# Casts of weight chunks moved from VectorE to converting DMAs

## The chip, the cores and the metric

The program runs on the 8 cores of one Trainium2 chip, in two dies of four cores. All cores run the same instructions. The metric is the device time in microseconds (us) of the slowest core. Engines are named PE (TensorE; PEld is its weight load), DVE (VectorE), ACT (ScalarE), POOL or Pool (GpSimd) and SP (SyncE, which here issues DMAs only).

## The reference

One layer of a decoder block over 1024 tokens of width 1024, with 256 memory tokens. The input is normalised and projected by one wide matrix; the result feeds a sparse attention A (8 heads, the best 256 keys of each query), a gated linear recurrence B (4 heads) and a cross-attention C into the memory; each is projected by its own matrix, gated, summed, and projected once more:

```python
h = rms_norm(x, norm_in)
proj = h @ w_in                    # split into q, k, v, z of A, indexer, q, f, i, g of B, q, z of C, gates
oa = dsa_attention(qa, ka, va, qi, ki, wi) * silu(za)
ob = rms_norm(hgrn2_recurrence(silu(qb), fb, ib, lb), o_norm_b) * silu(gb)
oc = memory_attention(qc, kc, vc) * silu(zc)
ys = einsum('bsnc,ncd->bsnd', stack([oa, ob, oc]), w_branch)
out = x + (sigmoid(gates) * ys).sum(branches) @ w_out
```

All of it is in float32.

## The kernel before

Each core computes one tile of 128 tokens, and for it the keys, values and states of all 8 tiles. The weights come in 97 chunks of 128 x 1024 float32 (512 KB). PE multiplies in a shorter format (fp32r), so each float32 factor is split into a high part (the value rounded to fp32r) and a low part (what the rounding left), and each product is three matmuls (lines 1181 to 1183).

A chunk goes through four hands. SP loads it into `raw` (L481). DVE or ACT casts it into `w_hi` (L883 or L644; `HI_DVE` lists DVE's 46 chunks, ACT has 51). DVE or Pool subtracts it into `w_lo`, which lies in the same memory as `raw` (L889 or L535; `LO_DVE` lists DVE's 48, Pool has 49). Then PE uses both. `raw`/`w_lo` and `w_hi` are rings of seven slots each, and a chunk has the same slot number in both; `HI_AFTER[c]` is the projection (job) after which chunk c's slot is free, and both the load and the cast wait for `proj_done` of that job.

The order of everything is static. `timeline()` is a list of about 150 steps; every engine walks through it in its own program order, and in each step it does its share and then the splits (high and low) of the chunks that `SPLIT_AT` has for that step. PE runs ahead through its projections by the counts in the table `FILL`. The top-256 search of A is 32 rounds on DVE (L930, L931), given out between the steps by the table `TOPK_AT`.

Names that the text uses: `fb`, `ib`, `qa`, `za`, `va`, `ka`, `gate`, `br` are projections. The products of the recurrence's levels are PE L1343, fed by Pool's L590 (`bm`). `positions` is a step in which Pool fills the position rows (L599 to L605). `attend` is one head of A: logits (PE L1354, L1355), mask (DVE L1046), exp (ACT L750), turn (PE L1305), product with the values (PE L1491). `kmean` and its DVE part L1142 to L1151 make the keys of two heads; `k_low` is the last thing they write.

Of the kernel before, what the change touches and what calls it, by code (L numbers as in the profile page):

```python
# [64 lines left out]
LO_DVE = {0, 2, 7, 11, 13, 14, 15, 16, 18, 20, 21, 23, 28, 29, 30, 31, 32, 33, 34, 35, 36, 38, 39, 42, 43, 44, 45, 49,  # L65
          50, 56, 57, 59, 60, 61, 62, 68, 70, 71, 76, 79, 82, 83, 88, 89, 91, 92, 93, 96}

HI_DVE = {0, 1, 2, 3, 8, 14, 17, 19, 20, 22, 23, 25, 29, 31, 36, 37, 40, 41, 42, 43, 44, 46, 49, 50, 51, 59, 62, 65,
          66, 67, 68, 69, 71, 72, 74, 75, 76, 78, 82, 83, 84, 86, 90, 93, 94, 96}


LAG = {"br": 2, "fb": 2, "ka": 3, ("br", (0, 0)): -13, ("br", (1, 0)): 1, ("br", (1, 1)): 3, ("br", (2, 0)): 8,
# [148 lines left out]
def hybrid_layer(nc, x, mem, params_in, gains_in, w, out):  # L221
# [18 lines left out]
    HI_AT, HI_AFTER = places(RING)  # L240
# [5 lines left out]
    SPLIT_AT = []  # L246
    for c in range(NCH):
        at = c // 2 if c < RING else STEP[HI_AFTER[c]] + LAG.get(JOBS[HI_AFTER[c]], LAG.get(JOBS[HI_AFTER[c]][0], 1))
        at = max([at] + SPLIT_AT[-1:])
        SPLIT_AT.append(min(at, min(STEP[j] for j in range(len(JOBS)) if c in USES[j]) - 1))  # L250
    assert SPLIT_AT == sorted(SPLIT_AT)


    BANK, BEFORE, owner, at = [], [], {}, 0
# [16 lines left out]
    with ExitStack() as ctx:  # L271
        sems = {}

        def sem(name):
            if name not in sems:
                sems[name] = ctx.enter_context(nc.semaphore(name))
            return sems[name]
# [168 lines left out]
        def hi_by_dve(c):  # L446

            return c in HI_DVE

# [4 lines left out]
        def loaded(c):  # L454

            return (sem(f"raw_in{RAW_AT[c]}"), 16 * RAW_AT[:c + 1].count(RAW_AT[c]))

        def high_part(c):

            mine = sum(hi_by_dve(i) == hi_by_dve(c) for i in range(c + 1))  # L460
            return (sem("w_hi_dve" if hi_by_dve(c) else "w_hi_act"), mine)

        def low_part(c):
# [4 lines left out]
        def chunks_at(at):  # L468

            return [c for c in range(NCH) if SPLIT_AT[c] == at]  # L470
# [49 lines left out]
        def _(pool):  # L520
# [9 lines left out]
            def lo(c):  # L530
                if lo_by_dve(c):
                    return
                lows[0] += 1
                pool.wait_ge(*high_part(c))
                pool.tensor_tensor(w_lo[:, RAW_AT[c], :], raw[:, RAW_AT[c], :], w_hi[:, HI_AT[c], :].bitcast(F32),  # L535
                                   ALU.subtract).then_inc(sem("w_lo_pool"), 1)

            link(pool.memset(ident[:], 0.0))
            pool.affine_select(out=ident[:], in_=ident[:], compare_op=ALU.not_equal, fill=1.0, base=0,
# [67 lines left out]
                pool.wait_ge(sem("positions"), 1)  # L607

            for at, step in enumerate(TL):
                for c in chunks_at(at):  # L610
                    lo(c)
                if step[0] == "causal":
                    pool.wait_ge(sem("index_sum"), IDX_HEADS)
                    own_tile(NONCAUSAL).then_inc(sem("index_causal"), 1)
                elif step[0] == "mask":
                    level_mask(step[1])
                elif step[0] == "decay_exp":
                    decay(step[1])
                elif step[0] == "level":
                    level(step[1])  # L620
                elif step[0] == "positions":
                    positions()
                elif step[0] == "qaturn":
                    pool.wait_ge(sem("bias"), 1)
                    own_tile(BIG).then_inc(sem("bias_causal"), 1)
# [3 lines left out]
        def _(act):  # L629
# [5 lines left out]
                act.wait_ge(sem("act_chain"), chain[0])  # L635

            def hi(c):
                if hi_by_dve(c):
                    return
                act.wait_ge(*loaded(c))  # L640
                if HI_AFTER[c] >= 0:

                    act.wait_ge(sem("proj_done"), HI_AFTER[c] + 1)
                act.activation(w_hi[:, HI_AT[c], :], raw[:, RAW_AT[c], :], ACT.Copy).then_inc(sem("w_hi_act"), 1)  # L644
# [204 lines left out]
        def _(dve):  # L849
# [35 lines left out]
            def lo(c):  # L885
                if not lo_by_dve(c):
                    return
                dve.wait_ge(*high_part(c))
                dve.tensor_tensor(w_lo[:, RAW_AT[c], :], raw[:, RAW_AT[c], :], w_hi[:, HI_AT[c], :].bitcast(F32),  # L889
                                  ALU.subtract).then_inc(sem("w_lo_dve"), 1)  # L890
# [647 lines left out]
```

## Time and profile before

| | before |
|---|---|
| three runs | 470.59, 470.83, 471.2 us; median 470.83 |
| the profiled execution | 471.03 us, span of its slowest core (core 0) 469.3 us |
| spans of the cores | 459.6 (core 2) to 469.3 (core 0) us |
| granted clock, mean | 0.949 (core 0) to 0.978 (core 1) |
| busy share of core 0 | PE 90%, DVE 71%, ACT 46%, POOL 36% |
| chain that ended last | PE 76%, DVE 8%, DMA 6%, ACT 5%, issue 2% |
| DMA | 58.63 MB, mean 125 GB/s |

The span runs from the first to the last instruction of a core; 1.73 us of the execution lie around it. The chain is followed back from the last instruction, at each step to what released it. "Issue" is time in which an engine waited for nothing that the profile shows. In rows of single instructions or runs of them, the columns are start (us from the span's start), duration (us), engine, line, operation, output and inputs; in brackets is the idle time ahead of it and what ended it.

### The profile page before, as it was taken

How to read it: one execution, taken by the hardware profiler on the slowest of the kernel's cores; microseconds unless marked ns; L12 is line 12 of the kernel's file. 1: busy time of each engine (PE TensorE's matmuls, PEld its weight loads, DVE VectorE, ACT ScalarE, POOL GpSimd, SP SyncE). 2: the span in 40 equal slices, each digit the busy share in tenths (PEclk: the TensorE clock that was granted, in tenths of full speed). 3: DMA queues.
4: the chain of work that ended last, by engine and by line, in shares of the span. 5: the costliest groups of instructions: out<-in, count | busy, mean ns of one | idle time of the engine just before them, and what ended most of it. 6: DMA issues, size and time to landing. Idle time of an engine off the chain costs nothing.

```text
span 469.3 us, 6016 instructions; the slowest of 8 cores (459.6 to 469.3 us)
## 1 busy us (share of the span) xinstructions
PE 422.0 (90%) x2348; PEld 363.4 (77%) x2348; DVE 335.2 (71%) x420; ACT 216.1 (46%) x281; POOL 170.6 (36%) x123
## 2 busy tenths in 40 slices
PE   1657895999999998999999999999998999978876
PEld 1546674888888888999999999998776878857654
DVE  3564577285489889999898999996527593964653
ACT  3384865053576597122106152251548354575220
POOL 2382650335210211432704369223502441536230
PEclk9969987997999999999999999999999999989679
DMA  7966514414104314002163144433053035144133
GB/s 217 314 232 217 193 45 175 179 46 179 35 12 159 110 45 180 3 0 91 37 234 130 51 181 179 134 124 108 39 195 120 1 112 203 46 177 180 32 148 134
DMA packets 16300, 58.63 MB, mean 125 GB/s; under 512 B 1936, under 2 KB 1936, under 8 KB 16272
## 3 DMA queue, kind: packets, MB, share of 16 engines
q1 hardware_dynamic: 16272, 58.25, 35.3%
q8 instruction: 19, 0.31, 0.3%
q14 instruction: 9, 0.07, 0.0%
HBM read 57.72 MB, written 0.52 MB: 124 GB/s over the span
## 4 chain that ended last, share of the span: by engine, by line
PE 76%; DVE 8%; DMA 6%; ACT 5%; issue 2%; POOL 1%; SPq 1%; ACTq 0%; DVEq 0%
PE pj L1181 21%; PE pj L1182 20%; PE pj L1183 20%; DMA xt<-in_x 4%; PE px L1305 3%; PE px L1491 3%; DMA raw<-in_w 3%; PE px L1343 2%; PE px L1449 1%; PE px L1473 1%; POOL w_lo L535 1%; DVE w_lo L889 1%; DVE bb L1005 1%; DVE xt L864 1%; ACT w_hi L644 1%
## 5 line engine op out<-in xcount | busy, mean ns | idle before, releaser
L535 POOL TENSOR_TENSOR w_lo<-raw,w_hi 128x1024 fp32r<-128x1024 f32 x49 | 127.3, 2615 | 214.7 <-DVE w_hi L883 158.3
L1181 PE MATMUL pj<-w_hi,h_hi 128*128 128x256 f32 (+1 forms) x360 | 118.7, 330 | 9.0 <-DVE w_lo L889 3.5
L1183 PE MATMUL pj<-w_hi,h_lo 128*128 128x256 f32 (+1 forms) x360 | 116.1, 323 | 0.0
L1182 PE MATMUL pj<-w_lo,h_hi 128*128 128x256 f32 (+1 forms) x360 | 115.9, 322 | 0.0
L1181 PEld LDWEIGHTS pj<-w_hi,h_hi 128*128 128x128 f32 x360 | 70.2, 195 | 15.8 <-DVE w_lo L889 3.7
L1183 PEld LDWEIGHTS pj<-w_hi,h_lo 128*128 128x128 f32 x360 | 70.2, 195 | 4.9
L1182 PEld LDWEIGHTS pj<-w_lo,h_hi 128*128 128x128 f32 x360 | 70.4, 196 | 4.5 <-issue 0.2
L889 DVE TENSOR_TENSOR w_lo<-raw,w_hi 128x1024 fp32r<-128x1024 f32 x48 | 66.4, 1398 | 8.2 <-ACT w_hi L644 7.2
L644 ACT ACTIVATE w_hi<-raw 128x1024 fp32r<-128x1024 f32 x51 | 52.3, 1052 | 25.8 <-DMA raw<-in_w 23.5
L1181 PE MATMUL pj<-h_hi,w_hi 128*128 128x512 f32 x144 | 59.1, 411 | 1.5 <-issue 1.5
L1182 PE MATMUL pj<-h_lo,w_hi 128*128 128x512 f32 x144 | 57.6, 400 | 0.0
L1183 PE MATMUL pj<-h_hi,w_lo 128*128 128x512 f32 x144 | 57.4, 399 | 0.0
L883 DVE CAST w_hi<-raw 128x1024 fp32r<-128x1024 f32 x46 | 40.2, 886 | 4.6 <-DMA raw<-in_w 4.4
L930 DVE MAX8 m<-score 128x8 f32<-128x1024 f32 x32 | 39.1, 1222 | 0.5
L931 DVE MATCH_REPLACE8 score<-m,score 128x1024 f32<-128x1024 f32 x32 | 38.7, 1209 | 0.0
L1181 PEld LDWEIGHTS pj<-h_hi,w_hi 128*128 128x128 f32 x144 | 28.1, 195 | 7.8 <-issue 2.1
L1182 PEld LDWEIGHTS pj<-h_lo,w_hi 128*128 128x128 f32 x144 | 28.1, 195 | 6.0 <-issue 0.2
L1183 PEld LDWEIGHTS pj<-h_hi,w_lo 128*128 128x128 f32 x144 | 27.9, 194 | 6.1
L1305 PE MATMUL px<-ident,xt 128*128 128x128 f32 x80 | 13.4, 323 | 17.5 <-DVE xt L864 17.5
L571 POOL TENSOR_TENSOR bd<-bd,bk 128x896 f32<-128x896 f32 x4 | 8.5, 2133 | 54.0 <-ACT bd L746 54.0
L1305 PEld LDWEIGHTS px<-ident,xt 128*128 128x128 f32 x80 | 11.4, 167 | 19.7 <-DVE xt L864 10.2
L864 DVE SCALAR_TENSOR_TENSOR xt<-xt,ssq,gain_rows 128x1024 f32<-128x1024 f32 x10 | 15.0, 1503 | 11.3 <-ACT ssq L648 11.3
(227 smaller groups left out, 664.6 us busy)
## 6 DMA issues: line engine op xcount, KB each, us to landing
raw<-in_w SPq DMA_DIRECT2D x97, 512.0 KB, 5.1
xt<-in_x SPq DMA_DIRECT2D x8, 512.0 KB, 7.1
gain_rows<-in_gains SPq DMA_DIRECT2D x2, 512.0 KB, 8.4
xt<-in_mem SPq DMA_DIRECT2D x2, 512.0 KB, 12.9
xo<-in_x SPq DMA_DIRECT2D x1, 512.0 KB, 4.3
out<-xo SPq DMA_DIRECT2D x2, 256.0 KB, 2.0
params<-in_params SPq DMA_DIRECT2D x1, 42.5 KB, 15.0
```

Source lines behind the costliest of these rows:

```text
L535: pool.tensor_tensor(w_lo[:, RAW_AT[c], :], raw[:, RAW_AT[c], :], w_hi[:, HI_AT[c], :].bitcast(F32), ALU.subtract).then_inc(sem("w_lo_pool ...
L644: act.activation(w_hi[:, HI_AT[c], :], raw[:, RAW_AT[c], :], ACT.Copy).then_inc(sem("w_hi_act"), 1)
L864: dve.scalar_tensor_tensor(out=t[:], in0=t[:], scalar=ssq[:, a:a + 1], in1=gain_rows[gain][:], op0=ALU.mult, op1=ALU.mult).then_inc(sem("h ...
L883: dve.tensor_copy(w_hi[:, HI_AT[c], :], raw[:, RAW_AT[c], :]).then_inc(sem("w_hi_dve"), 1)
L889: dve.tensor_tensor(w_lo[:, RAW_AT[c], :], raw[:, RAW_AT[c], :], w_hi[:, HI_AT[c], :].bitcast(F32), ALU.subtract).then_inc(sem("w_lo_dve"), 1)
L930: link(dve.max(m8[:], score[:]))
L931: link(dve.match_replace(score[:], m8[:], score[:], TAKEN))
L1181: pe.matmul(o, a_hi, b_hi, start=first, stop=False)
L1182: pe.matmul(o, a_hi, b_lo, start=False, stop=False)
L1183: return pe.matmul(o, a_lo, b_hi, start=False, stop=last)
L1305: last = pe.transpose(dst[:, i * P:(i + 1) * P], src[:, i * P:(i + 1) * P], ident[:])
L1491: last = pe.matmul(px[h % 2][:, 0:A_DIM + 1], pt[h % 2][:, i * P:(i + 1) * P], va[:, i, h, :], start=i == 0, stop=i == NT - 1)
```

## The change

24 chunks between number 36 and number 78 leave `HI_DVE` and form a new set, `HI_DMA`. For them no engine casts. Pool issues a DMA from the weights in HBM straight into `w_hi`, whose type is fp32r while the source's is float32, so that the DMA converts. SP still loads the same chunk into `raw` as well, since the low part needs it. The DMA stands in Pool's program at step `HIGH_AT[c]`, ahead of the splits of that step, and waits for `proj_done` of the job that frees the slot. Each ring slot has its own semaphore `w_hi_in<slot>`, on which the subtraction waits. Every subtraction on DVE and Pool now also waits for its `raw` load by itself.

```diff
@@ -65,8 +65,9 @@
 LO_DVE = {0, 2, 7, 11, 13, 14, 15, 16, 18, 20, 21, 23, 28, 29, 30, 31, 32, 33, 34, 35, 36, 38, 39, 42, 43, 44, 45, 49,
           50, 56, 57, 59, 60, 61, 62, 68, 70, 71, 76, 79, 82, 83, 88, 89, 91, 92, 93, 96}
 
-HI_DVE = {0, 1, 2, 3, 8, 14, 17, 19, 20, 22, 23, 25, 29, 31, 36, 37, 40, 41, 42, 43, 44, 46, 49, 50, 51, 59, 62, 65,
-          66, 67, 68, 69, 71, 72, 74, 75, 76, 78, 82, 83, 84, 86, 90, 93, 94, 96}
+HI_DVE = {0, 1, 2, 3, 8, 14, 17, 19, 20, 22, 23, 25, 29, 31, 82, 83, 84, 86, 90, 93, 94, 96}
+
+HI_DMA = {36, 37, 40, 41, 42, 43, 44, 46, 49, 50, 51, 59, 62, 65, 66, 67, 68, 69, 71, 72, 74, 75, 76, 78}
 
 
 LAG = {"br": 2, "fb": 2, "ka": 3, ("br", (0, 0)): -13, ("br", (1, 0)): 1, ("br", (1, 1)): 3, ("br", (2, 0)): 8,
@@ -250,6 +251,8 @@
         SPLIT_AT.append(min(at, min(STEP[j] for j in range(len(JOBS)) if c in USES[j]) - 1))
     assert SPLIT_AT == sorted(SPLIT_AT)
 
+    HIGH_AT = {c: min(STEP[HI_AFTER[c]], SPLIT_AT[c]) for c in HI_DMA}
+
 
     BANK, BEFORE, owner, at = [], [], {}, 0
     for j, (kind, n) in enumerate(JOBS):
@@ -457,7 +460,9 @@
 
         def high_part(c):
 
-            mine = sum(hi_by_dve(i) == hi_by_dve(c) for i in range(c + 1))
+            if c in HI_DMA:
+                return (sem(f"w_hi_in{HI_AT[c]}"), 16 * sum(HI_AT[i] == HI_AT[c] for i in HI_DMA if i <= c))
+            mine = sum(hi_by_dve(i) == hi_by_dve(c) for i in range(c + 1) if i not in HI_DMA)
             return (sem("w_hi_dve" if hi_by_dve(c) else "w_hi_act"), mine)
 
         def low_part(c):
@@ -531,9 +536,15 @@
                 if lo_by_dve(c):
                     return
                 lows[0] += 1
+                pool.wait_ge(*loaded(c))
                 pool.wait_ge(*high_part(c))
                 pool.tensor_tensor(w_lo[:, RAW_AT[c], :], raw[:, RAW_AT[c], :], w_hi[:, HI_AT[c], :].bitcast(F32),
                                    ALU.subtract).then_inc(sem("w_lo_pool"), 1)
+
+            def high(c):
+
+                pool.wait_ge(sem("proj_done"), HI_AFTER[c] + 1)
+                pool.dma_start(w_hi[:, HI_AT[c], :], w[c]).then_inc(sem(f"w_hi_in{HI_AT[c]}"), 16)
 
             link(pool.memset(ident[:], 0.0))
             pool.affine_select(out=ident[:], in_=ident[:], compare_op=ALU.not_equal, fill=1.0, base=0,
@@ -607,6 +618,9 @@
                 pool.wait_ge(sem("positions"), 1)
 
             for at, step in enumerate(TL):
+                for c in sorted(HIGH_AT):
+                    if HIGH_AT[c] == at:
+                        high(c)
                 for c in chunks_at(at):
                     lo(c)
                 if step[0] == "causal":
@@ -635,7 +649,7 @@
                 act.wait_ge(sem("act_chain"), chain[0])
 
             def hi(c):
-                if hi_by_dve(c):
+                if hi_by_dve(c) or c in HI_DMA:
                     return
                 act.wait_ge(*loaded(c))
                 if HI_AFTER[c] >= 0:
@@ -885,6 +899,7 @@
             def lo(c):
                 if not lo_by_dve(c):
                     return
+                dve.wait_ge(*loaded(c))
                 dve.wait_ge(*high_part(c))
                 dve.tensor_tensor(w_lo[:, RAW_AT[c], :], raw[:, RAW_AT[c], :], w_hi[:, HI_AT[c], :].bitcast(F32),
                                   ALU.subtract).then_inc(sem("w_lo_dve"), 1)
```

Two places, as the engines' programs have them. In Pool's program around the step `positions`, before (the four subtractions ahead are those of chunks 52 to 55, the first one behind is that of chunk 58):

```order
L535 TENSOR_TENSOR w_lo<-raw,w_hi 128x1024 [waits w_hi_act] x4
L599 MEMSET q_rows 64x1024 [waits w_lo_pool,b_o]
L599 MEMSET k_rows 64x2048 [waits pool_chain]
L600 MEMSET k_rows 1x2048 [waits pool_chain]
L601 IOTA k_rows 1x2048 [waits pool_chain]
L604 MEMSET q_rows 1x128 [waits pool_chain] x8
L605 IOTA q_rows 1x1024 [waits pool_chain]
L535 TENSOR_TENSOR w_lo<-raw,w_hi 128x1024 [waits w_hi_act,positions]
L535 TENSOR_TENSOR w_lo<-raw,w_hi 128x1024 [waits w_hi_act]
```

and after (the subtractions of chunks 52 to 54 stand ahead of the first row):

```order
L541 TENSOR_TENSOR w_lo<-raw,w_hi 128x1024 [waits w_hi_act,raw_in6]
L547 DMA w_hi<-in_w 128x1024 [waits proj_done]
L610 MEMSET q_rows 64x1024 [waits w_lo_pool,b_o]
L610 MEMSET k_rows 64x2048 [waits pool_chain]
L611 MEMSET k_rows 1x2048 [waits pool_chain]
L612 IOTA k_rows 1x2048 [waits pool_chain]
L615 MEMSET q_rows 1x128 [waits pool_chain] x8
L616 IOTA q_rows 1x1024 [waits pool_chain]
L541 TENSOR_TENSOR w_lo<-raw,w_hi 128x1024 [waits w_hi_act,raw_in0,positions]
L547 DMA w_hi<-in_w 128x1024 [waits proj_done]
L541 TENSOR_TENSOR w_lo<-raw,w_hi 128x1024 [waits w_hi_act,raw_in6]
```

A DMA (chunk 59), which waits for the end of projection `br` (2, 0), now stands ahead of the memsets, and another (chunk 62) behind chunk 58's subtraction. In DVE's program at the first head of `attend`, before (`ta_126`, `ta_127` hold keys and their norms, `oa` is the head's output):

```order
L1164 TENSOR_TENSOR oa<-oa,az 128x64 [waits dve_chain]
L883 CAST w_hi<-raw 128x1024 [waits proj_done,raw_in2]
L889 TENSOR_TENSOR w_lo<-raw,w_hi 128x1024 [waits w_hi_dve]
L883 CAST w_hi<-raw 128x1024 [waits proj_done,raw_in3]
L1142 SCALAR_TENSOR_TENSOR ta_126<-ta_126,params,ta_127 128x1024 [waits read_act,a_krms]
L1150 CAST k_twice<-ta_126 64x1024 [waits a_logits,a_kn]
L1151 TENSOR_TENSOR k_low<-ta_126,k_twice 64x1024 [waits dve_chain]
L1150 CAST k_twice<-ta_126 64x1024
L1151 TENSOR_TENSOR k_low<-ta_126,k_twice 64x1024 [waits dve_chain]
L889 TENSOR_TENSOR w_lo<-raw,w_hi 128x1024 [waits w_hi_act]
L883 CAST w_hi<-raw 128x1024 [waits proj_done,raw_in1]
L889 TENSOR_TENSOR w_lo<-raw,w_hi 128x1024 [waits w_hi_dve]
```

and after:

```order
L1179 TENSOR_TENSOR oa<-oa,az 128x64 [waits dve_chain]
L904 TENSOR_TENSOR w_lo<-raw,w_hi 128x1024 [waits w_hi_in2,raw_in2]
L1157 SCALAR_TENSOR_TENSOR ta_126<-ta_126,params,ta_127 128x1024 [waits read_act,a_krms]
L1165 CAST k_twice<-ta_126 64x1024 [waits a_logits,a_kn]
L1166 TENSOR_TENSOR k_low<-ta_126,k_twice 64x1024 [waits dve_chain]
L1165 CAST k_twice<-ta_126 64x1024
L1166 TENSOR_TENSOR k_low<-ta_126,k_twice 64x1024 [waits dve_chain]
L904 TENSOR_TENSOR w_lo<-raw,w_hi 128x1024 [waits w_hi_act,raw_in0]
L904 TENSOR_TENSOR w_lo<-raw,w_hi 128x1024 [waits w_hi_in1,raw_in1]
```

The casts of chunks 68, 69, 71 and 72 are gone. In Pool's program ahead of that place, after (chunks 65, 66 and 67 are subtracted, then the DMAs of 68, 69, 71 and 72 are issued, then 69 and 72 are subtracted):

```order
L541 TENSOR_TENSOR w_lo<-raw,w_hi 128x1024 [waits w_hi_in4,raw_in4]
L541 TENSOR_TENSOR w_lo<-raw,w_hi 128x1024 [waits w_hi_in0,raw_in0]
L541 TENSOR_TENSOR w_lo<-raw,w_hi 128x1024 [waits w_hi_in5,raw_in5]
L547 DMA w_hi<-in_w 128x1024 [waits proj_done] x4
L541 TENSOR_TENSOR w_lo<-raw,w_hi 128x1024 [waits w_hi_in3,raw_in3]
L541 TENSOR_TENSOR w_lo<-raw,w_hi 128x1024 [waits w_hi_in4,raw_in4]
L541 TENSOR_TENSOR w_lo<-raw,w_hi 128x1024 [waits w_hi_act,raw_in6]
```

Before, the same stretch held the subtractions alone, and that of chunk 69 waited for DVE's cast.

## Rows read from the trace of the kernel before

**Rows 1.** Windows of core 0: length, busy us by engine, clock, DMA share, GB/s.
```profile
190.00:340.00 150.00, 150.00 (x1057) 140.03 (x1056) 134.11 (x170) 48.18 (x74) 65.46 (x46) 1.00 0.29 102
340.00:400.00 60.00, 57.40 (x295) 46.78 (x294) 35.44 (x47) 32.52 (x31) 15.03 (x6) 1.00 0.34 123
250.00:260.00 10.00, 10.00 (x81) 9.75 (x81) 8.65 (x13) 7.79 (x13) 4.77 (x2) 1.00 0.57 208
```

**Rows 2.** PE's longest wait from 190 to 400 us: total, times, longest.
```profile
PE pj L1181 <- issue: 1.5, 1, 1.5
```

**Rows 3.** The casts by source line: durations in ns, first and last start.
```profile
L883 DVE CAST w_hi<-raw x46: 679/687/2909, 8.8 to 461.8; 128x1024 fp32r<-128x1024 f32 x46
```

**Rows 4.** Timeline of Pool, DVE and PE where chunk 69 is first used.
```profile
354.95 2.37 POOL L535 TENSOR_TENSOR w_lo<-raw,w_hi 128x1024 fp32r<-128x1024 f32 x1 [20.21 <-DVE w_hi L883]
357.42 0.47 PE L1181 MATMUL pj<-h_hi,w_hi 128*128 128x512 f32 x1 [1.46 <-issue]
...
361.33 1.22 DVE L1151 TENSOR_TENSOR k_low<-ta,k_twice 64x1024 fp32r<-64x1024 f32 x1
...
363.10 0.48 PE L1354 MATMUL px<-k_twice,q_both 128*128 128x512 f32 x1
```

**Rows 5.** Timeline of SP: loads issued when a slot came free.
```profile
238.45 1.76 SPq L481 DMA_DIRECT2D raw<-in_w  x4
269.83 1.75 SPq L481 DMA_DIRECT2D raw<-in_w  x4
284.53 0.80 SPq L481 DMA_DIRECT2D raw<-in_w  x2
375.83 0.33 SPq L481 DMA_DIRECT2D raw<-in_w  x1
```

**Rows 6.** Timeline of ACT and DVE: casts that waited for a load.
```profile
277.97 1.06 ACT L644 ACTIVATE w_hi<-raw 128x1024 fp32r<-128x1024 f32 x1 [1.10 <-DMA raw<-in_w]
...
379.15 2.00 DVE L883 CAST w_hi<-raw 128x1024 fp32r<-128x1024 f32 x1 [0.78 <-DMA raw<-in_w]
```

**Rows 7.** Timeline of Pool and PE around `positions`, and one small Pool operation.
```profile
61.99 1.15 POOL L562 TENSOR_SCALAR_AFFINE_SELECT lmask<-lmask 128x64 bf16<-128x64 bf16 x1
...
284.18 0.95 POOL L599 MEMSET q_rows<- 64x1024 f32 x1
...
292.88 1.02 POOL L605 IOTA q_rows<- 1x1024 f32 x1
294.64 2.40 POOL L535 TENSOR_TENSOR w_lo<-raw,w_hi 128x1024 fp32r<-128x1024 f32 x1 [0.75 <-ACT w_hi L644]
297.10 0.50 PE L1181 MATMUL pj<-w_hi,h_hi 128*128 128x512 f32 x1
```

**Rows 8.** Timeline of Pool and PE at level 4 of the recurrence.
```profile
213.77 0.73 POOL L590 TENSOR_TENSOR bm<-bf,q_t 128x256 f32<-128x256 f32 x1
221.38 5.17 POOL L535 TENSOR_TENSOR w_lo<-raw,w_hi 128x1024 fp32r<-128x1024 f32 x2 [6.88 <-DVE w_hi L883]
227.21 0.72 POOL L590 TENSOR_TENSOR bm<-bf,q_t 128x256 f32<-128x256 f32 x1
229.55 1.05 PE L1343 MATMUL px<-bm 128*128 128x128 f32 x8
```

**Rows 9.** Timeline of ACT, DVE and PE from projection `qa` to chunk 50.
```profile
251.48 0.60 ACT L680 ACTIVATE sqb<-px 128x512 f32<-128x512 f32 x1 [3.39 <-PE px L1460]
260.07 0.69 DVE L969 SCALAR_TENSOR_TENSOR az<-az,pj 128x512 f32<-128x512 f32 x1
261.29 0.28 PE L1181 MATMUL pj<-w_hi,h_hi 128*128 128x256 f32 x1
...
268.28 0.39 PE L1181 MATMUL pj<-w_hi,h_hi 128*128 128x512 f32 x1
```

**Rows 10.** Timeline of DVE and PE: a wait of DVE, and chunk 76's first use.
```profile
321.13 0.74 DVE L1132 TENSOR_SCALAR q_both<-px,scaled 64x512 fp32r<-64x512 f32 x1 [4.66 <-PE px L1305]
...
385.59 0.39 PE L1181 MATMUL pj<-h_hi,w_hi 128*128 128x512 f32 x1
```

## The prediction

> **What bounds the kernel now.** I read the windows first, because a mean over the span says little here: DVE is at 71% over the span, but the casts that go lie in one stretch. From 190 to 340 us DVE is busy for 134.11 of 150 us, which looks like a bound, but PE is busy for all 150.00 of them, and from 340 to 400 us for 57.40 of 60 [rows 1]. Then the waits of PE over both: its longest, 1.5 us, is the only one that could have to do with a cast [rows 2]. So PE bounds the stretch in which the change lies, and DVE merely keeps up with it. The chain of waits says the same for the whole span (PE 76%, DVE 8%). The most that the change can bring in this stretch is 60 - 57.40 = 2.6 us, 0.55% of the time, and the question is rather what new waits it makes for PE. For that I read the timeline around the tightest hand-overs from Pool, ACT and DVE to PE.
>
> **What it removes.** 24 casts at a median of 0.687 us [rows 3] are 16.5 us of DVE. That work is beside PE's. Where DVE comes earlier to its next operation, it waits there longer: at 321.13 us it already waits 4.66 us for PE [rows 10], and search rounds that are over earlier help nobody ahead of such a point. I cost this at nothing, up to the one place where a cast ends a wait of PE.
>
> That place is chunk 69. Pool, which had waited 20.21 us for DVE's cast, subtracts from 354.95 to 357.32, and PE starts on it at 357.42 after 1.46 us of idle time; the profile calls this "issue", but the end of Pool's operation is 0.1 us ahead of it [rows 4]. After the change the DMA of chunk 69 is issued once `ka` (1) is over, about 340 us, and Pool can subtract right behind the DMAs of 71 and 72, which wait for the slots of `gate` (1, 0) at about 346.3. That is some 351 us, 5 us ahead of PE. The 1.46 us go. But what is late next? PE comes to the logits at 363.10, and needs `k_low`, which DVE ends at 361.33 + 1.22 = 362.55 [rows 4]; that chain hangs on ACT and not on a weight cast, so it doesn't move. PE 1.46 us earlier would be there at 361.64 and wait until about 362.6. Of 1.46 us, 0.5 are left. Behind it PE is busy to 400 us, so these 0.5 are kept: **-0.5 us**.
>
> **What it adds: Pool's time to issue.** The trace has no DMA from Pool. From below, SP spends 0.33 us on one [rows 5]; from above, a whole pass of Pool over a chunk takes 2.40 us [rows 7]. Pool works out something for each of 128 rows in a DMA, so I take the nearest small operation of Pool, 1.15 us for an affine select on 64 columns [rows 7], and say u = 1.1 us. The Trainium skill ("DMA: Bandwidth & Descriptors", "Latency and other measured facts") gives about 1 us to the first byte of a DMA from GpSimd against 0.6 for the hardware queues; by it the term below would be 0.7 instead of 0.8, and no run here shows it yet.
>
> Most issues stand where Pool idles. One doesn't: the DMA of chunk 59 stands ahead of `positions`. Pool starts `positions` at 284.18 now, ends it at 293.90, and starts chunk 58's subtraction at 294.64, which ends at 297.04; PE starts on chunk 58 at 297.10 [rows 7]. There is no room between these two. The slot that the DMA waits for comes free at 284.5 (SP's load for it is issued at 284.53 [rows 5]). So `positions` starts at 284.5 + u in place of 284.18, and ends at 294.2 + u; the subtraction starts there, and no longer at 294.64: u - 0.3 later, with PE stopped for as long. **+0.8 us** with u = 1.1; from 0.0 (u = 0.33) to 2.1 (u = 2.4).
>
> **What it adds: time to land.** A single load lands 379.15 - 375.83 = 3.3 us after its slot came free [rows 5, 6]. The fourth of a group of four lands 277.95 - 269.83 = 8.1 us after it [rows 5, 6], so each further one costs at most (8.1 - 3.3) / 3 = 1.6 us; taking instead the busy share, 208 GB/s at a share of 0.57 [rows 1] is 365 GB/s, 1.4 us for 512 KB. How fast a converting DMA moves, no row shows; from below 1.4 us for each, from above I allow twice the slower figure, 3.2 us. I take 1.6, as for a plain load. The hand-overs then are:
> - Level 4 of the recurrence. Pool issues the DMAs of 40 and 41 behind its operation of 213.77, at 214.5 to 216.7. They land at about 219.5 and 221.5, and the two subtractions end at about 224.5, where they now end at 226.55 [rows 8]. PE takes level 4 at 229.55, when Pool's part is over at 227.93 [rows 8], so there are 3.7 us of slack in all: 0. At 3.2 us for each the slack still holds.
> - Chunks 42 and 43: DVE, at about 236.4, waits a us or two for the DMAs issued at 232, and ends with chunk 43 where it ends now, since it has two casts fewer; PE takes both chunks behind the 56 matmuls of the state. 0.
> - The group freed by `qa` at 238.45: four loads [rows 5] and now two DMAs. The last load (chunk 47) lands at 238.45 + 8.1 + 2 x 1.6 = 249.8. ACT casts it (1.05 us) ahead of its operation at 251.48 [rows 9], so it may land as late as 250.4. Behind that operation hangs DVE's reading of `za`, which ends at 260.76, and PE needs its bank at 261.29 [rows 9]: 0.5 us more. So it decides from 250.9, and 249.8 is 1.1 us ahead: 0.
> - Seven transfers freed by `za` at 252.9: the last at 252.9 + 8.1 + 3 x 1.6 = 265.8; chunk 50, the tightest of them, is the third load and lands two transfers ahead of that, 262.6, and with DVE's 1.2 us of subtraction it is there 4 us ahead of PE, which takes it at 268.28 [rows 9]. 0.
> - Chunk 76: slot free at 375.83, DMA issued by 376.9 and landed at about 381, subtraction over by 383; PE takes it at 385.59 [rows 10]. 0.
>
> For the fixed part of these, the Trainium skill ("DMA: Bandwidth & Descriptors", "Anatomy of one DMA") fits 2.0 us plus the bytes at 436 GB/s for a DMA from GpSimd, 3.2 us for a chunk by estimate, against the 3.3 us that the trace shows for SP's. With its figure all of the zeros above stay zeros.
>
> **The sum.** The profiled execution took 471.03 us (span 469.3 and 1.73 around it). -0.5 + 0.8 = +0.3, so 471.3. It lay 0.2 us above the median of the three runs, so for the median I say **471.1 us**: no change that can be measured, since a measurement of this kernel tells about 0.2% (0.94 us) from nothing.
>
> **The rivals.**
> - *The converting DMAs are slow or crowd the loads.* It is decided at chunk 47: it costs from a landing at 250.9 on. At 3.2 us for each converting DMA, SP's last load of that group lands at 238.45 + 8.1 + 2 x 3.2 = 253.0, and PE stops for 2.1 us for the bank of `za`. With the +0.3 of the sum, 471.1 + 2.1 = 473.2. If a converting DMA took 5 us, 250.9 would be passed by 5.6 us and chunk 44 would be late too, about 477. For it: two queues on the same 16 engines, a share of 0.57 already in 250 to 260 us [rows 1]; the conversion is the one thing no row shows. Against it: 3 to 5 us of slack at most other hand-overs.
> - *Pool's issue is dear.* With u = 2.4 the place at 284 us costs 2.1 us, and level 6 of the recurrence, which stands behind two issues at 232, about 1 more: 471.1 + 1.3 + 1 = 473.4. It passes 0.94 us from u of about 1.8 on. Against it: such a figure would be as much as a whole pass of Pool over 128 x 1024.
> - *Faster.* Issue is cheap (u = 0.4), so chunk 58 costs 0.1, and the logits behind chunk 69 don't wait, because DVE has fewer operations on which a longer duration can fall: casts go up to 2.909 us [rows 3]. Then the 1.46 us of chunk 69 stay whole: 470.8 + 0.1 - 1.5 = 469.4. For it: 16.5 us fewer on an engine at 134 of 150. Against it: PE at 150 of 150 in the same window.
> - *The moved casts do not relieve DVE.* The DMAs could be waited for where the casts stood. Then nothing changes in the sum but the place of DVE's idle time, and the time is that of the forecast; I count it there.
>
> **How the numbers follow.** Forecast (no change, +-0.94 us) 0.44. Slow or crowding DMAs 0.23 and dear issue 0.15, together slower 0.38. Faster 0.18. The forecast's own range is 470.2 to 471.8. For 8 in 10 I leave out about 1 in 10 on each side: down to 469.5, where the faster case stands, and up to 475.0, past both slower cases at their stated prices and short of the 5 us conversion.
>
> **What would show it.** In the profile after: PE without a wait at chunk 69 (near 357 us) and with a short one at the logits behind it; a wait of PE for Pool's subtraction near 297 us, of u - 0.3; Pool's issues of about 1.1 us where it had idled; landings near 4 to 6 us from issue; DVE's busy time down by 16 us and its idle time up by as much. I am wrong if PE stops anywhere between 190 and 284 us: then a DMA landed late. I am wrong on the other side if the time falls by over 1 us: then DVE held PE somewhere that its busy PE did not show.

## The result

Before 470.78 us (median of 10 runs), after 479.63 us (9 runs). The ratio is **1.0176, 95% interval 1.0149 to 1.0203**: 8.9 us slower between the medians and 8.3 by the ratio, where I had forecast 471.1 us, at most 475.0. (Executions in which one die ran at a lower clock are left out of all ratios; in experiments 1 to 3 one always did, so there the spans of cores 0 to 3, whose clock was not touched, are compared.) The profiled execution after took 479.38 us. Its page, with the lines that answer to those shown of before:

```profile
span 477.7 us, 6087 instructions; the slowest of 8 cores (464.5 to 477.7 us)
PE 419.2 (88%) x2348; PEld 360.9 (76%) x2348; DVE 325.2 (68%) x396; ACT 216.4 (45%) x281; POOL 182.8 (38%) x147
DMA packets 19757, 71.22 MB, mean 149 GB/s; under 512 B 2320, under 2 KB 2320, under 8 KB 19728
q0 software_dynamic: 3456, 12.58, 7.5%
L904 DVE TENSOR_TENSOR w_lo<-raw,w_hi 128x1024 fp32r<-128x1024 f32 x48 | 73.6, 1557 | 17.5 <-ACT w_hi L658 11.0
L547 POOL DMA_DIRECT2D w_hi<-in_w x24 | 13.4, 563 | 41.4 <-PE pj L1198 41.4
raw<-in_w SPq DMA_DIRECT2D x97, 512.0 KB, 5.7
w_hi<-in_w POOLq DMA_DIRECT2D x24, 512.0 KB, 6.4
```

The change does what it says: 24 transfers of Pool, 12.58 MB more, and DVE's busy time down from 335.2 to 325.2 us. DVE's casts alone went from 40.2 to 16.2 us, which is 24 us and not the 16.5 that I had from their median. But its 48 subtractions now take 73.6 us in place of 66.4, and the sums of `merged` 4.0 us more; why such operations are longer comes below. An issue costs Pool 0.563 us, half of my 1.1. A converting transfer lands 6.4 us after its issue (6.2 to 7.5 over the cores, all medians), a raw chunk after 5.7 (5.1 before).

**Where PE becomes late.** PE's program is the same in both kernels, so each matmul of one trace can be set against the same matmul of another. The difference of the two start times is PE's lateness; what it grows by in a stretch was lost there. The table gives this growth in us, against core 0 of the kernel before, whose times the column heads use: A 244 to 270 (the group freed by `qa`, chunk 47), B 270 to 308 (`positions`, chunk 58), C 308 to 333 (casts of the queries), D 333 to 359 (chunk 69), E 359 to 370 (logits of the second head group), F 370 to 410. Each number is a median over the cores that its row names; each column has its own median, so a row need not add up.

```
                             A      B      C      D      E      F
before (its 8 cores)       -0.05   0.00   0.00   0.00   0.00   0.00
after, median              +0.92  +0.57  +0.91  -1.76  +3.91  +0.07
after, least and most       0/3.6  .5/.9  0/4.0 -1.8/-.2 1.6/4.6  .1/.1
tiny hi (cores 0-3)        -0.09  +0.58  +1.87  -1.77  +1.34  +0.07
SP extra (cores 0-3)       +1.46   0.00   0.00   0.00  -0.01  -0.01
from SBUF (cores 0-3)      +2.22  +0.95  +0.53  -1.77  +7.16  +0.06
no hi (8 cores)            +0.01  +0.03  +1.67  -1.78  +1.38  +0.93
Pool tiny (cores 2-5)      -0.03  +0.59   0.00  +0.01   0.00  +0.01
tiny, lows to DVE (4)      -0.04  +0.74   0.00  -1.00  +1.08  +0.36
first 11 chunks (2-5)      +1.19  +0.04   0.00  +0.13  -0.01  +0.06
all, lows to DVE (0-3)     +0.35  +0.57  +0.25  -1.77  +1.35  +0.55
late 12, lows to DVE (0-3) +0.03  +0.04  +0.46  -1.78  +1.38  +0.55
last 13 chunks (0-3)        0.00  +0.74  +1.57  -1.77  +3.71  +0.08
chunk 69 alone (0-3)        0.00  +0.03  +0.02  -1.64  +1.19  +0.45
closing run (8 cores)      -0.02  +0.03   0.00  -1.76  +1.34  +0.55
```

The first row is what makes this view sharp: within 240 to 410 us the eight cores of the kernel before go alike to 0.1 us in nearly every column, though their spans differ by 10 us (they part earlier, while the first rows load). The exceptions are core 5 with 1.1 us at B, and cores 3 and 7 with 0.4 and 0.7 at E. After the change four places lose (A, B, C, E), and D wins back 1.8. Over the stretch the eight cores are +1.0 to +8.2 us late (mean 5.1), and the time is that of the slowest.

**Place A.** Core 3, with 1.8 us, has the longest stop here. Windows (columns as in [rows 1]), then ACT and PE:

```profile
240.00:250.00 10.00, 10.00 (x78) 9.51 (x77) 6.21 (x7) 0.93 (x2) 1.12 (x2) 1.00 1.02 350
254.09 1.06 ACT L658 ACTIVATE w_hi<-raw 128x1024 fp32r<-128x1024 f32 x1 [3.36 <-DMA raw<-in_w]
255.05 0.58 ACT L694 ACTIVATE sqb<-px 128x512 f32<-128x512 f32 x1
256.56 0.36 PE L1196 MATMUL pj<-w_hi,h_hi 128*128 128x256 f32 x1 [1.77 <-DVE w_lo L904]
```

The transfer engines are full (share 1.02, 350 GB/s; 0.57 and 208 in [rows 1]). The slot came free at 240.43, so chunk 47 landed 13.6 us later; over the eight cores it is 11.9 to 15.3, where I had worked out 11.4 and a limit of 12.45. The one core with 11.9 lost nothing. The stop is half of what core 3 loses here (3.6 us): the granted clock is 0.91 from 250 to 260 us and 0.92 from 260 to 270, which is 3.4 us at half of full speed and costs 1.7.

**Place E.** Core 4, DVE, Pool and PE, the window behind, and L1157 over the whole run (min/median/max ns); below it the same of core 0 of the kernel before, where it is L1142:

```profile
358.69 3.42 DVE L1157 SCALAR_TENSOR_TENSOR ta<-ta,params,ta 128x1024 f32<-128x1024 f32 x1 [4.82 <-ACT ta L662]
358.63 2.39 POOL L541 TENSOR_TENSOR w_lo<-raw,w_hi 128x1024 fp32r<-128x1024 f32 x1 [8.29 <-DMA raw<-in_w]
366.14 0.63 PE L1369 MATMUL px<-k_twice,q_both 128*128 128x512 f32 x1 [2.69 <-DVE k_low L1166]
367.50:370.00 2.50, 2.50 (x8) 1.97 (x7) 2.50 (x1) 0.00 (x0) 2.50 (x2) 0.56 0.00 0
L1157 DVE SCALAR_TENSOR_TENSOR ta<-ta,params,ta x4: 1280/1286/3415, 335.7 to 419.6; 128x1024 f32<-128x1024 f32 x4
```
```profile
357.34 1.28 DVE L1142 SCALAR_TENSOR_TENSOR ta<-ta,params,ta 128x1024 f32<-128x1024 f32 x1 [2.47 <-ACT ta L648]
366.36 4.72 POOL L535 TENSOR_TENSOR w_lo<-raw,w_hi 128x1024 fp32r<-128x1024 f32 x2 [9.04 <-DVE w_hi L883]
L1142 DVE SCALAR_TENSOR_TENSOR ta<-ta,params,ta x4: 1276/1284/1285, 335.4 to 414.7; 128x1024 f32<-128x1024 f32 x4
```

This is what I had not thought of. In the kernel before, Pool's subtraction of chunk 72 waited for DVE's cast, and DVE cast it only behind the scaling of the keys and `k_low`. So DVE's own order kept Pool off while DVE did its urgent work. After the change Pool starts as soon as the data is there, in this core 0.06 us ahead of DVE, and DVE's 1.28 us become 3.42: both end within 1.1 us of each other. PE waits 2.69 us for `k_low`, and then has a granted clock of 0.56 in a window of 2.5 us, near the lower of its levels (1.2 GHz), before it is back at 1.00. That low clock is a large part of E: in cores 0, 1, 3, 4 and 6 PE stops for 2.0 to 2.8 us, the clock falls for 3.4 us (about 1.7 us lost), and E is 3.8 to 4.6; in core 7 PE stops for 2.16 us, the clock stays at 1.00, and E is 2.4; in cores 2 and 5 the stop is 1.4 us, and E is 1.6. All 32 executions of this line before took 1.27 to 1.29 us; after, its longest in each core is 1.5 to 3.4.

### The profile page after: what moved, and what is told of

The parts are those of the page before. It is cut to its first block, busy times and chain, and to the rows that moved or that the text cites. A ratio compares the mean times of both kernels' runs of the same rounds, so it can differ in the third digit from the quotient of the medians.

```text
span 477.7 us, 6087 instructions; the slowest of 8 cores (464.5 to 477.7 us)
## 1 busy us (share of the span) xinstructions
PE 419.2 (88%) x2348; PEld 360.9 (76%) x2348; DVE 325.2 (68%) x396; ACT 216.4 (45%) x281; POOL 182.8 (38%) x147
## 3 DMA queue, kind: packets, MB, share of 16 engines
q0 software_dynamic: 3456, 12.58, 7.5%
## 4 chain that ended last, share of the span: by engine, by line
PE 59%; DVE 13%; DMA 10%; ACT 7%; issue 4%; POOL 4%; SPq 2%; DVEq 0%; ACTq 0%; POOLq 0%
PE pj L1196 17%; PE pj L1197 16%; PE pj L1198 16%; DMA raw<-in_w 5%; DMA xt<-in_x 3%; PE px L1320 3%; DVE w_lo L904 3%; POOL w_lo L541 2%; DMA w_hi<-in_w 2%; PE px L1506 2%; PE px L1358 1%; ACT w_hi L658 1%; DVE score L946 1%; ACT L665 1%; SPq L486 1%
## 5 line engine op out<-in xcount | busy, mean ns | idle before, releaser
L541 POOL TENSOR_TENSOR w_lo<-raw,w_hi 128x1024 fp32r<-128x1024 f32 x49 | 125.9, 2587 | 170.2 <-DVE w_hi L897 83.4
L904 DVE TENSOR_TENSOR w_lo<-raw,w_hi 128x1024 fp32r<-128x1024 f32 x48 | 73.6, 1557 | 17.5 <-ACT w_hi L658 11.0
L1320 PE MATMUL px<-ident,xt 128*128 128x128 f32 x80 | 12.3, 304 | 19.6 <-DVE xt L878 19.6
L547 POOL DMA_DIRECT2D w_hi<-in_w x24 | 13.4, 563 | 41.4 <-PE pj L1198 41.4
L1320 PEld LDWEIGHTS px<-ident,xt 128*128 128x128 f32 x80 | 10.4, 157 | 21.2 <-DVE xt L878 10.4
L878 DVE SCALAR_TENSOR_TENSOR xt<-xt,ssq,gain_rows 128x1024 f32<-128x1024 f32 x10 | 15.3, 1534 | 11.1 <-DMA gain_rows<-in_gains 8.6
```

What stands on the lines that cost most here:

```text
L547: pool.dma_start(w_hi[:, HI_AT[c], :], w[c]).then_inc(sem(f"w_hi_in{HI_AT[c]}"), 16)
L878: dve.scalar_tensor_tensor(out=t[:], in0=t[:], scalar=ssq[:, a:a + 1], in1=gain_rows[gain][:], op0=ALU.mult, op1=ALU.mult).then_inc(sem("h ...
L1320: last = pe.transpose(dst[:, i * P:(i + 1) * P], src[:, i * P:(i + 1) * P], ident[:])
```

## The experiments

Each is read by its row above; times are told where they say something of their own. For the first three: the mean span of cores 0 to 3 in the kernel before was 464.2 us beside them. The run with the raw loads cut, which an expectation names, gave no result.

**1. All of it but the bytes** ("tiny hi"), and **2. the bytes alone** ("SP extra").
```diff
-                pool.dma_start(w_hi[:, HI_AT[c], :], w[c]).then_inc(...)
+                pool.dma_start(w_hi[:, HI_AT[c], 0:16], w[c][:, 0:16]).then_inc(...)
```


> The changed kernel, but Pool's converting DMA brings only 16 of the 1024 columns (the high parts of these 24 chunks are wrong; Pool's waits and issues, SP's raw loads, the subtractions and their new waits all stay). Theory 1, crowding: 469 to 472 us, as with the raw loads cut. Theory 2, Pool's order and its issues: stays at 478 to 481 us. Theory 3, slow conversion: 469 to 472 us as well, so this run beside the one with raw loads cut tells theory 1 from theory 3.


```diff
                 sp.dma_start(raw[:, RAW_AT[c], :], w[c]).then_inc(...)
+                if c in EXTRA:
+                    sp.dma_start(w_over[:, HI_AT[c], :], w[c]).then_inc(...)
...
                 dve.wait_ge(*loaded(c))
+                if c in EXTRA:
+                    dve.wait_ge(sem(f"w_over_in{HI_AT[c]}"), ...)
```


> The kernel before with all its casts, and for the same 24 chunks one more plain load of 512 KB, issued by SP right behind the raw load, into the slot of w_hi, which DVE's cast waits for and then overwrites. It adds the bytes alone: no conversion, no issue by Pool. Theory 1, crowding: slower than the kernel before by as much as the change, 478 to 484 us (a little more, since DVE keeps its 16.5 us of casts). Theory 2 (Pool's order) and theory 3 (slow conversion): within 1 us of the kernel before, 470 to 472 us.


Without the bytes: 468.6 us, +4.4. With the bytes alone: 466.6, +2.4. So neither theory had it all. The bytes alone make place A and nothing else (+1.46, and not 8 us). The rest makes B and C without any bytes, but of E only 1.34 us, which is what chunk 69 gives back; the other 2 us of E need both (experiment 4 says why). Only in core 2, where Pool's subtraction reached into L1157 (2.08 us long), was E 3.77. In core 0 with the extra load, chunk 47's cast waits as in the changed kernel, though neither a conversion nor Pool has a part in it:
```profile
250.21 1.06 ACT L651 ACTIVATE w_hi<-raw 128x1024 fp32r<-128x1024 f32 x1 [4.20 <-DMA raw<-in_w]
252.21 0.39 PE L1190 MATMUL pj<-w_hi,h_hi 128*128 128x256 f32 x1 [0.97 <-POOL w_lo L542]
```
The run with 16 columns shows place C bare (core 0; Pool, DVE, PE):
```profile
315.07 9.64 POOL L541 TENSOR_TENSOR w_lo<-raw,w_hi 128x1024 fp32r<-128x1024 f32 x4 [0.49 <-ACT w_hi L658]
...
320.79 1.67 DVE L1149 CAST q_both<-q_both 64x512 fp32r<-64x512 f32 x1
322.50 0.76 DVE L1150 SCALAR_TENSOR_TENSOR q_both<-px,scaled,q_both 64x512 fp32r<-64x512 f32 x1
323.29 1.98 DVE L1152 CAST q_high<-q_both 64x1024 fp32r<-64x1024 f32 x1
325.30 0.69 DVE L1001 SCALAR_TENSOR_TENSOR merged<-gt,pj 128x512 f32<-128x512 f32 x1
...
326.08 0.47 PE L1196 MATMUL pj<-h_hi,w_hi 128*128 128x512 f32 x1 [1.51 <-issue]
```
Pool makes four low parts in a row. DVE's two casts take 1.67 and 1.98 us (0.42 and 0.69 in the kernel before), the one between them, which reads PSUM, its usual 0.76. They end 2.5 us late, DVE reads the bank of `br` (2, 1) until 325.99, and PE starts on that bank 0.09 us later, after 1.51 us of idle time. From this I formed theory B.

**3. The source in SBUF** ("from SBUF").
```diff
-                pool.dma_start(w_hi[:, HI_AT[c], :], w[c]).then_inc(...)
+                pool.dma_start(w_hi[:, HI_AT[c], :], h_hi[:, 0:4, 0:256].bitcast(F32)).then_inc(...)
```


> The changed kernel, but Pool's converting DMA reads its 4 KB a partition from SBUF (from h_hi, so the high parts are wrong data) instead of from HBM; bytes written, issues, waits and places are those of the changed kernel. Theory 1a, the core's own transfer engines are what is crowded: stays at 478 to 481 us, since the same bytes pass through the same 16 engines. Theory 1b, the HBM that the cores (or two cores of a pair) share is what is crowded: falls towards 470 to 474 us, and the spans of the cores no longer differ by 7 us within a pair. Theory 2, Pool's order: stays at 478 to 481 us.


473.7 us, +9.6: worse than the change. It doesn't tell 1a from 1b, since reading `h_hi` also cut the transfers into 1 KB pieces (12672 packets on that queue for 3456), and they landed after 7.7 to 8.0 us in cores 0 to 3 (medians), for 6.4 to 7.1 in the changed kernel. It shows one thing: with other landing times Pool's subtractions fall on other work. In core 1 the product behind L1157 was hit, twice, and place E cost 7.1 us:
```profile
358.64 3.29 DVE L1166 TENSOR_TENSOR k_low<-ta,k_twice 64x1024 fp32r<-64x1024 f32 x1
362.67 3.25 DVE L1166 TENSOR_TENSOR k_low<-ta,k_twice 64x1024 fp32r<-64x1024 f32 x1
366.02 0.76 PE L1369 MATMUL px<-k_twice,q_both 128*128 128x512 f32 x1 [5.22 <-issue]
```

**4. Nothing in the casts' place** ("no hi"), and **5. Pool's waits and issues alone** ("Pool tiny").
```diff
             if c in HI_DMA:
-                return (sem(f"w_hi_in{HI_AT[c]}"), 16 * sum(...))
+                return (sem("proj_done"), HI_AFTER[c] + 1)
...
-                for c in sorted(HIGH_AT):
-                    if HIGH_AT[c] == at:
-                        high(c)
```


> The changed kernel with nothing in the place of the 24 removed casts: Pool issues no transfer, the high part of these chunks keeps what the slot held, and the subtractions wait only for their raw chunk and for the slot to be free. So DVE has its 16.5 us back and nothing is paid for it. PE's first key-mean matmul less its first query-norm matmul (the stretch that took 81.7 us before and 84.1 to 84.3 us with transfers of 16 columns) tells what is paid. Theory A, Pool standing at proj_done and issuing is what costs 2.5 us there: the stretch returns to 81.7 us or less. Theory B, Pool's four low parts in a row (9.64 us) now lie beside DVE's casts of the queries and stretch them (1.67 and 1.98 us instead of 0.42 and 0.69), so that the read of a bank comes late and PE stops 1.5 us: the stretch stays at 83 us or more, since the four still run in a row. Whole time by A 470 us, by B 472.


```diff
+                pool.wait_ge(sem("proj_done"), HI_AFTER[c] + 1)
+                pool.dma_start(aside[:, sorted(EXTRA).index(c), :], w[c][:, 0:8]).then_inc(sem("aside_in"), 16)
```


> The kernel before with all its casts, and Pool issues in addition 24 converting transfers of 8 columns at the places of the change, each behind its wait for proj_done, into a place that nobody reads. It adds Pool's waits and issues alone. Theory A (Pool's order): the stretch of 81.7 us becomes 83.5 to 84.2 us. Theory B (low parts in a row beside DVE's casts): the removed casts are what lets the four low parts run in a row, so with the casts kept the stretch takes at most 82.2 us (0.4 us at the positions, where Pool stands before chunk 58's low part).


Theory A falls. The kernel that only leaves out 24 casts, and pays for nothing, is **slower**, by 0.8%: ratio 1.0082 (1.0032 to 1.0133), with 1.67 us at C (and 0.93 at F, which no run explains). At E it loses only what chunk 69 gives back. Its core 0, Pool and then DVE:
```profile
356.27 2.38 POOL L541 TENSOR_TENSOR w_lo<-raw,w_hi 128x1024 fp32r<-128x1024 f32 x1 [6.78 <-DMA raw<-in_w]
360.14 1.28 DVE L1154 SCALAR_TENSOR_TENSOR ta<-ta,params,ta 128x1024 f32<-128x1024 f32 x1 [3.81 <-ACT ta L659]
```
Pool is as free here as in the changed kernel, but chunk 72's load lands 5.0 to 6.3 us after its issue, and Pool's subtraction of it ends 1.4 to 2.7 us ahead of the scaling in all eight cores. In the changed kernel the same load takes 8.2 to 11.1 us, and the subtraction ends 0.5 to 2.3 us behind the scaling's start in all eight. So E's 2 us come from two things together: the cast that no longer keeps Pool off, and the later landing that the added transfers bring.

The kernel with Pool's issues alone is level: 1.0031 (0.9996 to 1.0066), and the one loss that all its cores share is B, 0.59 us. There (core 2) the issue stands ahead of `positions`:
```profile
280.63 0.58 POOL L544 DMA_DIRECT2D aside<-in_w  x1 [0.64 <-PE pj L1194]
281.25 0.94 POOL L607 MEMSET q_rows<- 64x1024 f32 x1
...
291.06 2.39 POOL L539 TENSOR_TENSOR w_lo<-raw,w_hi 128x1024 fp32r<-128x1024 f32 x1
293.51 0.50 PE L1192 MATMUL pj<-w_hi,h_hi 128*128 128x512 f32 x1 [0.45 <-POOL w_lo L539]
```

**6. The low parts of 66 and 67 to DVE** ("tiny, lows to DVE").
```diff
-          50, 56, 57, 59, 60, 61, 62, 68, 70, ...
+          50, 56, 57, 59, 60, 61, 62, 66, 67, 68, 70, ...
```


> The kernel with transfers of 16 columns (84.1 to 84.3 us in the stretch), but the low parts of chunks 66 and 67 are DVE's instead of Pool's; DVE makes them behind the query's casts and the read of the bank. Pool's run of four becomes one of two, over before DVE's casts of the queries. Theory B: the 1.5 us stop of PE goes, the stretch takes 82.4 to 82.8 us, and the two casts take 0.42 and 0.69 us again. Theory A: no change, 84.1 us or more.


As theory B said: C is 0.00, in each of four cores. Pool's run is over before DVE's casts begin, and they take 0.42 and 0.69 us (core 4):
```profile
314.10 4.75 POOL L541 TENSOR_TENSOR w_lo<-raw,w_hi 128x1024 fp32r<-128x1024 f32 x2 [0.31 <-ACT w_hi L658]
...
319.99 0.42 DVE L1149 CAST q_both<-q_both 64x512 fp32r<-64x512 f32 x1
...
321.24 0.69 DVE L1152 CAST q_high<-q_both 64x1024 fp32r<-64x1024 f32 x1
```

**7 and 8. The change in halves** (chunks 36 to 51, and 59 to 78).


> The change for the first 11 of the 24 chunks alone (36 to 51); the other 13 keep DVE's casts. The changed kernel lost 1 to 6 us, by core, between PE's first query-norm and first key-mean matmul (81.7 us before), and 0 to 4 us in the 79.6 us behind it. Crowding at the groups of seven transfers that start with chunks 44 to 51 (share of the transfer engines 1.0, 350 GB/s): the first stretch takes 83 to 86 us in the lagging core of a pair and 82 to 83 in the leading one, the second stays at 79.5 us. If it is the bunched low parts at chunks 64 to 67 alone, the first stretch takes 81.7 to 82 us in every core.

> The change for the last 13 of the 24 chunks (59 to 78) alone, the low parts where the change has them. If the causes are separate, PE's lateness is the changed kernel's without its first term: 0 around chunk 47, 0.6 us at the positions, 1.2 at the queries' casts (0 to 4 by core), -1.6 at chunk 69, 3.3 at the second head's logits, in sum 3.5 us: 473 to 476 us. If the late terms were only what follows from the first group's lateness: 471 us.


The first half has A (+1.19) and none of the others: 1.0041 (0.9986 to 1.0096). The second has B, C and E without A: 1.0090 (1.0043 to 1.0137). The places are separate; E does not follow from A.

**9. The whole change with three low parts to DVE** ("all, lows to DVE": 66, 67 and also 72), and **10. the same for the last 12 chunks** ("late 12").


> The whole change with all its bytes, but the low parts of chunks 66, 67 and 72 are DVE's instead of Pool's, so that Pool is idle while DVE makes the casts of the queries and the product that scales the keys (1.28 us before, up to 3.42 us in the changed kernel when a subtraction of Pool lies beside it). Theory B (a subtraction of Pool beside them stretches DVE's short work): PE's lateness against the kernel before, read matmul by matmul, no longer grows at the fourth head group's bank (0 instead of 1.2 us in the mean of the cores) and grows by 1.4 instead of 3.3 us at the second head's logits, where chunk 69's 1.8 us are given back; what is left is 1.5 us at the groups of transfers around chunk 47 and 0.6 us at the positions: 473 to 475 us instead of 479.6. Theory T (the transfers alone make the loss): no change, 478 to 481 us.

> The converting transfers for the 12 chunks from 62 on alone (without 36 to 51, which lie in the crowded groups, and without 59, which lies ahead of the positions), with the low parts of 66, 67 and 72 on DVE. All three causes that the runs so far name are out: PE's lateness against the kernel before stays at 0 up to chunk 69 and ends at -0.4 us (the 1.8 us stop goes and 1.4 come back): 470 to 471 us beside 470.5. If crowding matters behind chunk 62 as well, the lateness ends at +1 us or more.


The whole change then costs 1.0070 (1.0037 to 1.0103) in place of 1.0176: three of 97 low parts moved, no byte and no issue less, and E falls from 3.9 to 1.35 us in each of four cores, all of it the give-back of chunk 69. Experiment 10 came out at 1.0027 (0.9991 to 1.0063); it kept up to 1.3 us at C. Its core 3 says why: chunk 65 was still Pool's, its converted part landed late, and the cast started 0.60 us behind it and ended 0.29 behind it:
```profile
323.22 2.40 POOL L543 TENSOR_TENSOR w_lo<-raw,w_hi 128x1024 fp32r<-128x1024 f32 x1 [0.63 <-DMA w_hi<-in_w]
323.82 2.09 DVE L1151 CAST q_both<-q_both 64x512 fp32r<-64x512 f32 x1
```

**11. Chunk 69 alone.** `HI_DMA = {69}`, the other 23 cast by DVE.


> The change for chunk 69 alone, the one chunk whose cast PE waited for. My forecast gave it -0.5 us (1.46 us of stop less what the logits behind take back); the traces so far show -1.8 and +1.35, -0.4 us in sum. Expected: 470 us beside 470.5, not to be told apart by the time, but by PE's lateness: -1.8 us at chunk 69's matmuls, -0.4 us behind the second head's logits. If Pool's subtraction now lands beside DVE's scaling of the keys, +1 us or more instead.


0.9993 (0.9950 to 1.0037). PE gains 1.64 us at the chunk, gives back 1.19 at the logits and 0.45 at the next one: net zero.

**12. Each cause taken out by its own edit** ("closing run").
```diff
-HI_DMA = {36, 37, 40, 41, 42, 43, 44, 46, 49, ...
+HI_DMA = {36, 37, 40, 41, 49, ...
...
-          50, 56, 57, 59, 60, 61, 62, 68, 70, 71, 76, ...
+          50, 56, 57, 59, 60, 61, 62, 65, 66, 67, 68, 70, 71, 72, 76, ...
...
+    HIGH_AT[59] = 104
```


> 20 of the 24 converting transfers, with each cause that the runs have named taken out by its own edit: chunks 42, 43, 44 and 46, which share the transfers' path with the raw loads around chunk 47, are cast by DVE again; the transfer of chunk 59 is issued behind chunk 58's low part instead of ahead of the positions; the low parts of 65, 66, 67 and 72 are DVE's, so that no subtraction of Pool lies beside the queries' casts and the keys' scaling. If these three causes are the whole loss, PE's lateness against the kernel before is 0 around chunk 47, 0 at the positions, 0 at the queries' casts, and -1.8, +1.35 and +0.5 us behind (chunk 69's stop goes and comes back), in sum 0.1 us or less on the cores of an undisturbed clock, and the time is that of the kernel before within 1 us, where the change cost 8.9. If something else costs, it shows as a step at another place, or the sum is over 1 us. It is not expected to beat the kernel before: by the run with chunk 69 alone there is nothing to win.


**1.0021 (0.9965 to 1.0077)**: the executions that this ratio counts took 469.4 to 470.1 us, those of the kernel before beside it 468.7 to 472.8. A, B and C are 0.0 in the median, and D, E and F are chunk 69's three steps, which left +0.1 us where I had expected 0.1 or less; two cores (4 and 7) have 1.3 and 0.9 us at A and 0.7 at B as well. 20 of the 24 transfers with their 10.5 MB are still in it. So the loss was made at these four places, and not by the transfers wherever they lie. The run does not beat the kernel before, and none did.

## Why the prediction was wrong, step by step

- *PE bounds the stretch, and the 24 casts are worth nothing to it.* Worth nothing, yes. But I had costed their absence at nothing as well. **This is the step that failed**: "where DVE comes earlier to its next operation, it waits there longer". It left out whom the casts held back. They were the gate for Pool's low parts, and experiment 4 prices the gate's absence at 1.67 us at C, with no transfer in the kernel. The 16.5 us were too small as well: the casts that went took 24, since a median of 0.687 us leaves out the long ones (the mean of the 46 is 0.886).
- *What the lengthening is.* My rows had it: casts of 0.687 us in the median and 2.909 at most [rows 3]. The 2.9 us ones lie beside a subtraction of Pool; I used this figure only in the rival "faster", as something that could fall on less work. The Trainium skill ("SBUF — State Buffer", "SBUF: two separate sides") says that DVE and GpSimd take turns on one pair of ports, "an exclusive lock, not a bandwidth split", when DVE's operation has two SBUF inputs or is in a 2-port mode. The rows here agree: the casts, L1157, L1166 and L904, all on SBUF alone, end behind Pool's operation, and those that read PSUM (0.74 and 0.76 us) are never longer. By it C and E could have been on the list of rivals, at up to 2.4 us each, one pass of Pool.
- *Chunk 69: -0.5.* The parts were right: 1.8 us gained (I had 1.46), and the logits next, which took 1.35 back (I had 0.96). "Behind it these 0.5 are kept" was not: the next logits took the rest.
- *Pool's issue: +0.8 at chunk 58.* The place and the kind of wait were right, the loss is 0.57 to 0.59. u is 0.56, not 1.1; but the DMA also waits 0.64 us for PE, so that u - 0.3 would have given too little.
- *Landing: 0 everywhere.* At four of the five places that I listed, yes. Chunk 72 was not on the list: its load landed 8.2 to 11.1 us after its issue for 5.1 to 6.8 before, and that puts Pool's subtraction beside L1157 (experiment 4). At the group freed by `qa` the term was mis-sized: 11.9 to 15.3 us for 11.4, +0.9 in the median and 3.6 at most for 0. My 8.1 us for the last of four loads was core 0's; the same load of the kernel before took 7.4 to 10.0 us over its eight cores, so the margin of 1.1 us was never there in all of them. I had counted two of Pool's transfers in that group. But in core 3 those of 42 and 43, issued 6.4 us ahead of them, were still under way (one landed after 9.2 us), and the path was full at 350 GB/s. That does not fit every core: in core 5 these two had landed 1.1 us into the group, it moved 212 GB/s in the mean, and chunk 47 took the longest, 15.3 us. Experiment 2 shows that the bytes do it; what limits them in such a core stays open. The rival "slow or crowd" named this place and its price of 2.1 us. It was right on the place, and not on the whole: "crowd", not "slow", since SP's plain loads do the same (experiment 2).
- *The sum.* -0.5 + 0.8 + 0 gave +0.3; measured, in the mean of eight cores, A 1.5, B 0.6, C 1.2, D -1.6, E 3.3, F 0.1: +5.1. Of E's 3.3 some 1.35 are the give-back and 2.0 are Pool beside L1157 with the lower clock behind it (half-speed stretches in five of the eight cores, by an estimate of 1.7 us each about 1.1 of the 2.0). The forecast had no term for the clock.
- *From 5 to 8.9 us.* The time is that of the slowest core, and the losses are uneven. In the executions after, the quicker core of each pair (0 and 1, 2 and 3, ...) took 466.7 us in the mean and the other 474.6; in those of the kernel before beside experiments 4 to 7 it was 461.3 and 465.9. So the later core of a pair loses 8.8 us and the earlier 5.4, and the gap between them grows from 4.6 to 7.9 us. The bytes alone do not do that: with SP's extra load the gap is 5.9 us (5.1 before beside it, cores 0 to 3), with the first 11 chunks 5.2 (4.6). With the last 13 it is 7.8 (4.9), and the whole change with three low parts moved to DVE has 6.0 (4.9). So most of it goes with the second half and with Pool's low parts, as C and E do. What sets the two cores of a pair apart there I did not test, and it stays open.

## What to carry to other kernels

An engine's work is also a gate. Before a cast is moved away, ask who waited for it, and what that waiter will now run beside; a kernel in balance may owe its speed to an operation that comes late. Read the greatest duration of a line beside its median: a line of 0.69 us that reaches 2.9 collides with something, and the change moves the collision. And where one engine is busy throughout and runs the same program before and after, its lateness, matmul by matmul, tells causes of 0.5 us apart which the time of eight cores can't.

## What the runs showed of the hardware

- DVE's operations between SBUF operands take up to one pass of Pool longer when a subtraction of Pool is under way: 0.42 to 2.61 us (a cast of 64x512), 0.69 to 2.78 (64x1024), 1.28 to 3.42 (L1157), 1.22 to 3.29 (`k_low`), 1.21 to 3.44 (L904). MAX8, which reads one SBUF operand, stayed at 1.20 to 1.23 us in all its executions, also where a subtraction of Pool lay beside it.
- A converting transfer costs Pool 0.56 us whether it brings 16 or 1024 columns (0.564 and 0.563); from 1 KB pieces of SBUF 0.77.
- Its landing depends little on its size: median 4.8 to 6.4 us for 8 KB, 6.4 to 7.1 for 512 KB (cores 0 to 3). SP's plain extra load of 512 KB took 6.4 to 7.4 in the same cores.
- After 2.7 us in which PE stood for `k_low` (core 4), the granted clock was 0.56 for 2.5 us, and 1.00 in the next 10; in core 0 of the kernel before it is 1.00 throughout that place. After a stop of 2.16 us there (core 7) it stayed at 1.00. At C, PE's stop of 1.51 us (core 0, 16 columns) was followed by 1.00, and one of 2.11 us (core 1 of the changed kernel) by 0.83 over 10 us.
